# x fetched in two halves of the tokens, with the first chunk's weights between them

## What was changed

x comes as eight transfers of 256 KB instead of three of 512 KB and two of 256 KB: four for tokens 0 to 255, then the first chunk's `ada` and `w6` tiles, then four for tokens 256 to 511. Squares, sums, variances, roots and spread are made per half, in separate PSUM banks, and the first chunk's three products per half. The second half's square sums stand between the first half's products. The squares get a buffer for every piece, so they no longer wait for the sums. The number of `keep_awake` products and their places change, and VectorE folds the identity after two squares rather than before all of them. The second chunk's products follow those of the first as before.

```diff
@@ SyncE
-            for i, (k0, k1) in enumerate(XPARTS):
-                sp.dma_start(xT[:, k0:k1, :], d["xT"][:, k0:k1, 0:SEQ]).then_inc(x_in[i], 16)
+            def x_half(half):
+                t = slice(HALF * half, HALF * half + HALF)
+                for j in range(NPIECE):
+                    sp.dma_start(xT[:, 2 * j:2 * j + 2, t], d["xT"][:, 2 * j:2 * j + 2, t]).then_inc(x_in[NPIECE * half + j], 16)
+
+            x_half(0)
             for n, u in enumerate(UNITS):
...
                 sp.dma_start(raw[:, n % NRAW, 0:w], d[kind][i]).then_inc(raw_landed[n % NRAW], 16)
+                if u == ("w6", 0):
+                    x_half(1)
@@ GpSimd
-            for n in range(7):
+            roots(0)
+            low(0)
+            roots(2)
+            for n in range(1, 7):
                 low(n)
@@ ScalarE
+            for j in range(NPIECE):
+                square_even(0, j)
+            keep_roots(0)
...
+            high(0)
+            square_even(1, 0)
+            act.wait_ge(xn_done, 1)
+            act.wait_ge(mod_done, 2)
+            scale_shift(0, slice(0, HALF))
+            for j in range(1, NPIECE):
+                square_even(1, j)
+            act.wait_ge(xn_done, 2)
+            scale_shift(0, slice(HALF, HALF + P))
+            keep_roots(1)
+            for c in range(1, KD):
                 high(c)
@@ VectorE
+            ada_copy(0)
+            normalise_first(0)
+            modulation(0)
...
+            h_whole(0, first)
+            square_odd(1, 0)
...
+            h_rest(0, first)
+            for j in range(1, NPIECE):
+                square_odd(1, j)
+            dve.wait_ge(h_cut, 1)
+            variances(1)
+            normalise_first(1)
+            dve.wait_ge(xn_done, 2)
+            q4 = slice(HALF + P, SEQ)
+            dve.tensor_scalar(h_hi[:, 0, q4], xT[:, 0, q4], amul[:, 0:1], shift[:, 0:1], ALU.mult, ALU.add).then_inc(h_hi_done, 1)
+            h_whole(0, second)
...
+            h_rest(0, second)
@@ TensorE
-            keep_awake(12)
-            for j in range(KD // 2):
...
-                    keep_awake(2)
...
-            keep_awake(2)
+            keep_awake(16)
+            for j in range(NPIECE):
+                square_sums(0, j)
+                keep_awake(3)
             pe.wait_ge(ident_in, 16)
             pe.wait_ge(silc_done, 1)
+            spread_roots(0)
+            keep_awake(4)
             ada_half(0, 0)
...
             ada_half(0, 1).then_inc(ada_ready, 1)
             columns(0)
-            keep_awake(4)
+            keep_awake(6)
+
+            def first_chunk(half, wgt, h, first=False):
+
+                t = slice(HALF * half, HALF * half + HALF)
                 for i in range(6):
-                    if c == 0 and i == 5:
+                    if first and half == 0 and i == 5:
                         pe.wait_ge(rstd_done, 1)
...
+                    if first and half == 1 and i == 3:
+                        ada(1)
+                    last = pe.matmul(bank[i][:, t], wgt[:, 0, i * P:i * P + P], h[:, 0, t], start=(first and half == 0), stop=False)
+                return last
+
+            square_sums(1, 0)
+            pe.wait_ge(hi_done, 1)
+            pe.wait_ge(h_hi_done, 1)
+            first_chunk(0, w_hi, h_hi, True)
+            square_sums(1, 1)
+            pe.wait_ge(h_cut, 1)
+            first_chunk(0, w_hi, h_lo)
+            square_sums(1, 2)
+            pe.wait_ge(split_done, 1)
+            first_chunk(0, w_lo, h_hi)
+            square_sums(1, 3)
+            keep_awake(6, MISC_BANK[:, 2 * P:3 * P])
+            spread_roots(1)
+            pe.wait_ge(h_hi_done, 3)
+            first_chunk(1, w_hi, h_hi, True)
+            first_chunk(1, w_lo, h_hi)
+            pe.wait_ge(rstd_done, 2)
+            columns(1)
+            pe.wait_ge(h_cut, 2)
+            first_chunk(1, w_hi, h_lo).then_inc(split_used, 1)
```

More of the change, by code:

```diff
@@ L81 @@
 NSPLIT = 4
-XPARTS = ((0, 2), (2, 4), (4, 6), (6, 7), (7, 8))
-XPIECE = (0, 0, 1, 1, 2, 2, 3, 4)
+HALF = SEQ // 2
+NPIECE = KD // 2
 INST = [(2 * j + g, b) for j in range(2) for b in range(2) for g in range(2)] + [(j, None) for j in range(NPAIR)]
@@ L111, in core_program @@
         OWN_SUM, OWN_RSTD = MISC_BANK[0:OWN, 2 * P:2 * P + 1], MISC_BANK[:, 2 * P + OWN:2 * P + 2 * OWN]
+        SUM_BANK = (bank[0], bank[6])
+        ROOTS = (RSTD_BANK[:, 0:2 * P], MISC_BANK[:, 2 * P:4 * P])
         Q_BANK, NG_BANK, Z_BANK = bank[6], bank[7], bank[2]
@@ L177, in core_program @@
             ident32 = sb("ident32", [P, 32], F32, early)
+            h32 = sb("h32", [P, SEQ], F32, early)
             with ExitStack() as stats:
-                sq_even = sb("sq_even", [P, 2, SEQ], F32, stats)
-                sq_odd = sb("sq_odd", [P, 2, SEQ], F32, stats)
+                sq_even = sb("sq_even", [P, NPIECE, HALF], F32, stats)
+                sq_odd = sb("sq_odd", [P, NPIECE, HALF], F32, stats)
             x_own = sb("x_own", [P, KD, OWN], F32, early)
-            h32 = sb("h32", [P, SEQ], F32, early)
         with ExitStack() as mid:
@@ L209, in core_program @@
             "cols_in", "kon_in", "cs_in", "small_in", "mask_in", "rows_in", "xres_in", "ng_in", "xo_in"))
-        x_in = [sem(f"x_in{i}") for i in range(len(XPARTS))]
+        x_in = [sem(f"x_in{i}") for i in range(2 * NPIECE)]
         fills_done, consts_done = sem("fills_done"), sem("consts_done")
-        even_done, odd_done, sq_summed, ident_in, osq_own = (sem(n) for n in (
-            "even_done", "odd_done", "sq_summed", "ident_in", "osq_own"))
+        even_done, odd_done, ident_in, osq_own = (sem(n) for n in ("even_done", "odd_done", "ident_in", "osq_own"))
         var_ready, var_done, root_done, rstd_ready, rstd_done = (sem(n) for n in (
@@ L333, in _, with roots @@
             pool.wait_ge(fills_done, 2)
-            for m in (0, 2):
+            def roots(m):
                 pool.wait_ge(var_done, m + 2)
@@ L375, in _, with square_even, keep_roots, scale_shift @@
             act.activation(silc[:, 1, :], vecT[:, V_C:V_C + KD], ACT.Tanh, scale=0.5).then_inc(tanhc_done, 1)
-            for j in range(KD // 2):
[L377 to L380, removed]
+            def square_even(half, j):
+                act.wait_ge(x_in[NPIECE * half + j], 16)
+                if half:
+                    act.wait_ge(var_ready, 1)
+                act.activation(sq_even[:, j, :], xT[:, 2 * j, HALF * half:HALF * half + HALF], ACT.Square).then_inc(even_done, 1)
+            def keep_roots(half):
+                act.wait_ge(rstd_ready, half + 1)
+                act.activation(rstd[:, HALF * half:HALF * half + HALF], ROOTS[half], ACT.Copy).then_inc(rstd_done, 1)
+            def scale_shift(c, t):
+                act.activation(h_hi[:, c, t], xT[:, c, t], ACT.Identity, bias=shift[:, c:c + 1], scale=amul[:, c:c + 1])\
+                   .then_inc(h_hi_done, 1)
+            for j in range(NPIECE):
+                square_even(0, j)
+            keep_roots(0)
             def high(n):
@@ L387, in high @@
                 act.activation(w_hi[:, n % NSPLIT, 0:w], raw[:, UNIT[u] % NRAW, 0:w], ACT.Copy).then_inc(hi_done, 1)
-            for c in range(KD):
+            high(0)
[9 more added lines that the diff above has]
+            for c in range(1, KD):
                 high(c)
-                act.wait_ge(xn_done, c + 1)
+                act.wait_ge(xn_done, c + 2)
                 act.wait_ge(mod_done, 2 * c + 2)
[L394 to L398, removed]
+                scale_shift(c, slice(0, SEQ))
                 if c == 5:
                     act.wait_ge(xo_in, 16)
-                    act.activation(sq_odd[:, 0, :].rearrange("p (k t) -> p k t", k=KD), x_own[:, :, :], ACT.Square)\
+                    act.activation(sq_odd[:, 0:2, :].rearrange("p a (k t) -> p (a k) t", k=KD // 2), x_own[:, :, :], ACT.Square)\
                        .then_inc(osq_own, 1)
@@ L552, in _ @@
             link.n = 0
-            dve.wait_ge(ident_in, 16)
-            link(dve.tensor_reduce(ident32[:, :], ident.rearrange("p (g t) -> p t g", g=4), AX_X, ALU.add))
             dve.wait_ge(cols_in, 16)
@@ L560, in _, with square_odd, variances @@
             dve.tensor_scalar(silc[:, 0, :], silc[:, 0, :], 0.5, None, ALU.mult).then_inc(silc_done, 1)
[L561 to L566, removed]
+            def square_odd(half, j):
+                dve.wait_ge(x_in[NPIECE * half + j], 16)
+                x_odd = xT[:, 2 * j + 1, HALF * half:HALF * half + HALF]
+                dve.tensor_tensor(sq_odd[:, j, :], x_odd, x_odd, ALU.mult).then_inc(odd_done, 1)
+            def variances(half):
+                dve.wait_ge(var_ready, half + 1)
+                for m in range(2):
+                    dve.tensor_tensor_reduce(out=h32[:, 32 * m:32 * m + 32], in0=SUM_BANK[half][:, 32 * m:32 * m + 32],
+                                             in1=ident32[:, :], scale=1.0 / DM, scalar=EPS, op0=ALU.mult, op1=ALU.add,
```

(116 more changed lines are left out.)

## What the kernel has to compute

```
shift, scale, gate = split(silu(c) @ w_ada + b_ada, 3)
h = x * rsqrt(mean(x * x, axis=-1) + eps) * g_pre * (1 + scale) + shift
proj = h @ w_in                      # queries, keys, values, gates of all heads
... attention of both groups, output projection ...
out = x + gate * rms_norm(y @ w_out) * g_post
```

## Baseline

| | before |
|---|---|
| device time, median of 3 runs | 172.83 us (172.23 to 174.0) |
| span of the profiled execution, slowest core (its device time is not given) | 170.6 us |
| spans of the 8 cores | 168.9 to 170.6 us |
| TensorE matmuls busy | 160.6 us (94%) |
| VectorE, ScalarE, GpSimd busy | 88.4, 64.4, 51.7 us |
| moved | 39.83 MB, mean 234 GB/s |

### Its profile

One profiled execution on the slowest core, in us unless ns is written; L12 is line 12 of the kernel. 1 busy time (PEld: TensorE's weight loads), 2 busy tenths in 40 slices (PEclk: granted clock), 3 DMA queues, 4 the chain that ended last, 5 costly groups with the idle time before them and its releaser, 6 DMA issues.

```text
span 170.6 us, 3144 instructions; the slowest of 8 cores (168.9 to 170.6 us)
## 1 busy us (share of the span) xinstructions
PE 160.6 (94%) x1217; PEld 115.4 (68%) x1217; DVE 88.4 (52%) x189; ACT 64.4 (38%) x129; POOL 51.7 (30%) x44
## 2 busy tenths in 40 slices
PE   6589889999999999999999999999999999999990
PEld 6466556667766875368899888677787876556660
DVE  0142455674466448967851035895893477105312
ACT  3130233333043128724231253459837243145120
POOL 3001644263540502799943060323343000000001
PEclk9956999999999999999999999999999999999998
DMA  5899999999999997799977295033853899995001
GB/s 93 199 303 324 339 318 320 327 305 299 263 346 297 320 344 276 165 291 302 350 178 214 73 319 171 0 125 123 273 173 120 259 262 332 331 299 237 0 0 67
DMA packets 15135, 39.83 MB, mean 234 GB/s; under 512 B 3088, under 2 KB 3600, under 8 KB 15120
## 3 DMA queue, kind: packets, MB, share of 16 engines
q1 hardware_dynamic: 14832, 39.51, 74.7%
q10 hardware_dynamic: 288, 0.11, 0.4%
HBM read 39.35 MB, written 0.26 MB: 232 GB/s over the span
## 4 chain that ended last, share of the span: by engine, by line
PE 67%; issue 22%; DMA 4%; DVE 2%; POOL 1%; ACT 1%; POOLq 0%; ACTq 0%; DVEq 0%
PE bank L887 14%; PE bank L889 12%; PE bank L888 12%; PE bank L1030 4%; PE bank L911 4%; DMA kon<-in_consts 4%; PE bank L1079 2%; PE bank L942 2%; PE bank L937 2%; PE bank L994 2%; PE bank L990 2%; PE bank L1214 2%; PE bank L999 2%; PE bank L1188 2%; PE bank L1233 1%
## 5 line engine op out<-in xcount | busy, mean ns | idle before, releaser
L343 POOL TENSOR_TENSOR w_lo<-raw,w_hi 128x768 fp32r<-128x768 f32 (+2 forms) x24 | 39.3, 1646 | 48.3 <-ACT w_hi L387 48.2
L887 PE MATMUL bank<-w_hi,h_hi 128*128 128x264 f32 (+1 forms) x64 | 23.0, 359 | 0.0
L887 PE MATMUL bank<-h_hi,w_hi 128*128 128x512 f32 x52 | 21.7, 416 | 0.0
L888 PE MATMUL bank<-w_lo,h_hi 128*128 128x264 f32 (+1 forms) x64 | 21.6, 337 | 0.0
L889 PE MATMUL bank<-w_hi,h_lo 128*128 128x264 f32 (+1 forms) x64 | 21.5, 337 | 0.0
L889 PE MATMUL bank<-h_hi,w_lo 128*128 128x512 f32 x52 | 20.4, 393 | 0.0
L888 PE MATMUL bank<-h_lo,w_hi 128*128 128x512 f32 x52 | 20.4, 392 | 0.0
L387 ACT ACTIVATE w_hi<-raw 128x768 fp32r<-128x768 f32 (+2 forms) x24 | 16.5, 696 | 10.1 <-DMA raw<-in_w 5.2
L395 ACT ACTIVATE h_hi<-xT,shift,amul 128x512 fp32r<-128x512 f32 (+1 forms) x8 | 6.3, 789 | 27.2 <-DVE amul L592 27.2
L1030 PE MATMUL bank<-raw,h_own 128*64 128x512 f32 x64 | 16.0, 607 | 0.0
L497 ACT ACTIVATE pT<-bank 128x512 f32<-128x512 f32 x12 | 7.1, 596 | 18.1 <-PE bank L1214 18.1
(11 more groups left out here) (205 smaller groups left out, 258.1 us busy)
## 6 DMA issues: line engine op xcount, KB each, us to landing
raw<-in_ada SPq DMA_DIRECT2D x16, 512.0 KB, 13.1
raw<-in_wq SPq DMA_DIRECT2D x8, 512.0 KB, 13.1
raw<-in_gate SPq DMA_DIRECT2D x8, 512.0 KB, 4.3
raw<-in_wz SPq DMA_DIRECT2D x8, 512.0 KB, 7.7
raw<-in_wo SPq DMA_DIRECT2D x8, 512.0 KB, 10.1
raw<-in_w SPq DMA_DIRECT2D x8, 384.0 KB, 12.0
raw<-in_w2nd SPq DMA_DIRECT2D x8, 260.0 KB, 8.8
raw<-in_fv SPq DMA_DIRECT2D x8, 256.0 KB, 5.9
```

The lines of the kernel that those rows point to most:

```text
L343: pool.tensor_tensor(w_lo[:, s, 0:w], raw[:, UNIT[u] % NRAW, 0:w], w_hi[:, s, 0:w].bitcast(F32), ALU.subtract).then_inc(split_done, 1)
L887: pe.matmul(dst, l_hi, r_hi, start=start, stop=False)
L888: pe.matmul(dst, l_hi, r_lo, start=False, stop=False)
```

## Expected

Bound at the start by bytes (last in at about 18.0 us), then a serial chain: 3.4 us to 21.4, products to 25.0, second chunk at 25.8 instead of 27.58; gain 1.8 less 0.3 is 1.5, so 171.3 us, range 169.7 to 173.5.

## Timing with the edit

The edit cost 1.9% of the run time.

The changed kernel took 175.52 us (median of 4 runs, 175.32 to 175.66), the kernel before 172.53 us in the same comparison (171.52 to 174.0). The ratio is 1.0188, with a 95% interval of 1.0149 to 1.0226: slower, by 1.5 to 2.3%.

The account below looks back on a forecast made before the run.

Parts of the forecast that it names:

- First weights in at 14.5 us: Start of first chunk: its weights, now ahead of half of x, land at about 14.5 us; 1 MB takes 3.5 us.
- First half's products from about 16 us: First chunk: after the weights' copy (0.84 us) and scale, the first half's products run from about 16 us.
- Second half's products at 21.4 us, 3.4 us behind the last byte at 18.0: First chunk: squares, sums, variances, root, spread, normalise, scale and handovers total 3.4 us after x's last byte, giving 21.4 us.
- From the second half's first product to the second chunk 4.4 us: Products 2.4 us plus modulation products 1.2 reach 25.0 us; the second chunk starts at about 25.8 instead of 27.58.
- the wait for the modulation that the prediction named: Before the second chunk: its scale waits for its modulation columns, so it starts at about 25.8 us, products ending at 25.0.
- three groups of first-chunk products, put at 4.8 us: First chunk: three groups of 1.5 to 1.6 us, 4.8 us in all, half of it under the second half's transfer.
- 0.3 us taken off for x in rows of half the length: Transfers of x: half-length rows take 0.3 us off the 1.8 us gain, leaving 1.5.
- What the second chunk gains or loses reaches the end: After the first weight product TensorE is busy without a gap, so the second chunk's earlier start should reach the end.
- A lower clock as the strongest way to slower, near 174 us: Waits keep TensorE's clock at 0.57; second chunk near 28.7 us, time 174 us; chance of slower by over 1% 0.17.

## Looking back

### Why the prediction was wrong

The prediction said 171.3 us and faster; measured were 175.52 us and slower. The main cause is the order of TensorE's own instructions: with that order changed, and little else, 1.9 of the 3.0 us came back. The change makes the chain from squares over sums, roots and spread to the scaled tokens run twice, and it puts the second run behind the first half's products in one list that is worked through in order. The second half's last squares were done at 20.1 us, the last of their sums ran at 22.41, and the second half's first product started at 25.91, where the kernel before starts all tokens' products at 21.80. From there to the second chunk the change saves 1.0 us (4.79 in place of 5.78), but it starts 4.1 later: 3.1 us lost. Moving those sums and that spread up between the first half's products, and dropping six fillers that stood ahead of the spread (0.3 us at most), gave 2.1 us back in the trace and 1.9 in the time (173.64 us). The 0.7% that this kernel still took above the kernel before no run won back in the time.

The trace bears out here what the Trainium skill says on the page "TensorE: Matmul & The Clock Gate", in the section "Step-by-step: what each phase is for": matmuls stay in program order, and only weight loads are pulled ahead. A sum that had been ready for 2.3 us did not pass the products ahead of it.

Point by point:

- **First weights in at 14.5 us.** Right: with the fillers between the first half's sums left out and the second half's sums moved up, the copy of the weights did wait for their transfer on all eight cores and began at 13.8 to 14.6 us; in the kernel after it began at 14.69 on the profiled core, without a wait.
- **First half's products from about 16 us.** Wrong, 18.97 us. The prediction followed the weights and left out the modulation, whose products, copies and scaling took 3.8 us (from 15.19 us) ahead of the first product. TensorE came to the modulation product only at 15.2 us, behind the first half's sums, which the fillers held back to 12.3 us, the root, the spread and four more fillers. The modulation tile was there earlier: without those four fillers its product ran at 14.3 us without waiting for a transfer.
- **Second half's products at 21.4 us, 3.4 us behind the last byte at 18.0.** This step failed, and with it the forecast: 25.91 us, 4.5 later. It summed the durations of the chain as if each piece started when its data were there. Of the 4.5 us, the place in TensorE's list is 2.1 (25.91 to 23.80 with the sums and the spread moved up), the four fillers ahead of the modulation product another 0.6 (to 23.20, in a trace from another chip). The rest is mis-sized terms: once those delays were gone the profiled core waited for x until 19.23 us in place of 18.0 (the eight cores until 18.1 to 19.2), and the chain behind it took 4.0 in place of 3.4.
- **From the second half's first product to the second chunk 4.4 us.** Nearly right: 4.79, with the wait for the modulation that the prediction named. (The kernel before's three groups of first-chunk products, put at 4.8 us, are 4.6 in its chain of waits: 1.6, 1.6 and 1.36. That changes nothing here.)
- **0.3 us taken off for x in rows of half the length.** No run shows this term. The runs show the last of x waited for about 1 us later than the last of the same bytes before, and not why.
- **What the second chunk gains or loses reaches the end.** Right: 3.1 us at the second chunk, 3.3 us at the output's transfer.
- **A lower clock as the strongest way to slower, near 174 us.** It did not happen in this kernel: the granted clock was 1.00 from 8 to 16 us. That the time came out slower after all is no credit to this rival. It did see the sums standing behind the products, but gave them a price only at half the clock; at full clock they cost the 2.1 us.

The fillers have a part of their own. They are 14.6 us of TensorE's time in place of 10.2, and without the twelve between the first half's sums, these ended 1.5 us earlier. But on five of eight cores the granted clock then fell to 0.57 to 0.66 between 12 and 16 us, and the time was 176.91 us, no better. TensorE had worked only 0.43 of each us from 8 to 11 us on the slowest core, and not at all from 11 to 12, before its clock fell. This does not tell the cores apart: core 1 had worked 0.43 and then 0.09 and kept its clock, core 6 0.43 and then 0.28 and lost it. Why one core falls and another does not stays open. As the slowest core sets the time, this kernel paid either for these fillers or for the clock. The Trainium skill's page "TensorE: Matmul & The Clock Gate" (section "What's actually happening") has a gate that passes half or all of the clock's pulses by how busy the engine has been. The rows agree on the two levels: stretches of one us show a granted clock of 0.50 or 1.00, that is 1.2 or 2.4 GHz, and values between them only where the clock fell or rose inside the stretch.

The transfers were not the main cause. On the profiled core of the changed kernel nothing that the second half needs waits for x, and fetching all of x first, with the rest left as changed, made the kernel slower still (179.15 us), as TensorE then waited for the modulation tile until 18.35 us. They set the next bound: with TensorE's list mended, the last of x ended a wait on the profiled core at 19.23 us.

### What to carry to other kernels

Cutting a stage in two so that half of its work can hide under a transfer also doubles its serial chain; before counting the overlap, write down the in-order list of the engine that both halves share, and ask where in it the second half's short, urgent steps stand. A row that shows when data were ready, beside the row that shows when they were used, finds such a delay at once: here 20.1 and 22.41 us. Also price the bound that stays when the order is right (last byte plus the chain of one half plus the work left) against the kernel before, with measured terms: here, with the order mended and four fillers dropped, that was 19.2 + 4.0 + 4.8 = 28.0 us for the slowest core's second chunk, against 27.6 before, and the time was still 0.7% longer. And a product that only fills a wait is not free when urgent work stands behind it in the same list, nor is leaving it out: here the twelve fillers between the sums cost 1.5 us, and without them the clock took as much on the slowest core.

### What the runs showed of the hardware

VectorE's scaling of 128x256 took 0.41 us alone (in the kernel after), but 1.53 us while GpSimd subtracted the weights (20.64 to 22.17 us against GpSimd's 20.21 to 22.03, with all of x fetched first). The kernel before has the same on some cores, as the timeline of its core 7 shows:

```profile
18.08 1.80 POOL L343 TENSOR_TENSOR w_lo<-raw,w_hi 128x768 fp32r<-128x768 f32 x1 [3.16 <-ACT w_hi L387]
18.22 1.95 DVE L600 SCALAR_TENSOR_TENSOR h_hi<-xT,amul,shift 128x256 fp32r<-128x256 f32 x1
...
20.31 0.93 PE L990 MATMUL bank<-h_hi,w_hi 128*128 128x512 f32 x3 [1.87 <-DVE h_hi L600]
```

There the first product waited 1.87 us for an operation that takes 0.49 us on the profiled core. The Trainium skill's page "SBUF — State Buffer", section "Who interferes with whom", has the two engines share one pair of ports; for VectorE instructions that need this pair, whichever engine issues first holds it for its whole instruction while the other blocks. VectorE's operation ending just behind GpSimd's agrees with it (20.17 us against 19.88). Not every VectorE operation pays: in the kernel after, its product of x with a PSUM bank took the usual 0.41 us in the middle of GpSimd's subtraction.

```profile
15.60 1.81 POOL L351 TENSOR_TENSOR w_lo<-raw,w_hi 128x768 fp32r<-128x768 f32 x1 [2.06 <-ACT w_hi L410]
...
16.67 0.41 DVE L619 TENSOR_TENSOR xT<-xT,bank 128x256 f32<-128x256 f32 x1
```

The page of the kernel before was also that of a core with a lower clock: from 8 to 16 us the granted clock was 0.57 on cores 3 and 6 (on core 3 it was 0.50, that is 1.2 GHz, from 9 to 15 us, after TensorE had been busy for 0.3 of the 2 us from 6 to 8) and 1.00 on the other six, where the first product came at 20.3 to 21.2 us in place of 21.8. In the kernel after all cores lie between 0.991 and 1.000 in mean clock (0.976 to 1.000 before), and their second chunks start between 29.4 and 30.7 us: the clock is more even, but every core starts its second chunk later than the slowest one before (27.58 us).
